# Two tree levels on smaller stationary tiles, and early homes for the last four weight slabs

**Profile.** One profiled execution on the slowest core, in us unless ns is written; L12 is line 12 of the kernel. 1 busy time (PEld: TensorE's weight loads), 2 busy tenths in 40 slices (PEclk: granted clock), 3 DMA queues, 4 the chain that ended last, 5 costly groups with the idle time before them and its releaser, 6 DMA issues.

```text
span 301.6 us, 3864 instructions; the slowest of 8 cores (298.6 to 301.6 us)
## 1 busy us (share of the span) xinstructions
PE 294.5 (98%) x1538; PEld 251.0 (83%) x1538; DVE 199.7 (66%) x231; ACT 133.3 (44%) x159; POOL 1.3 (0%) x7
## 2 busy tenths in 40 slices
PE   8999999999999999999999999999999999999992
PEld 8788888888888888988888888888888888888861
DVE  0699879959997448466445767695566956523663
ACT  2998555231525525626545322433232450504563
POOL 0000000000000000001000000000000000000000
PEclk9999999999999999999999999999999999999999
DMA  6994473422056364384474322454451709440361
GB/s 134 314 312 158 163 190 103 137 73 72 0 127 206 101 195 141 108 230 143 148 234 130 125 76 72 136 193 69 154 147 62 202 9 239 166 154 2 90 189 70
DMA packets 12833, 42.00 MB, mean 139 GB/s; under 512 B 1552, under 2 KB 2832, under 8 KB 12816
## 3 DMA queue, kind: packets, MB, share of 16 engines
q1 hardware_dynamic: 12528, 41.24, 45.6%
q10 hardware_dynamic: 288, 0.52, 0.9%
HBM read 41.23 MB, written 0.52 MB: 138 GB/s over the span
## 4 chain that ended last, share of the span: by engine, by line
PE 91%; DMA 5%; ACT 1%; DVE 1%; issue 0%; SPq 0%; ACTq 0%
PE BW L870 29%; PE BZ L848 11%; PE BZ L892 7%; PE BY L1014 4%; PE BX L939 4%; PE BY L967 4%; PE BX L905 4%; PE BX L803 4%; PE BX L848 4%; PE BY L803 4%; PE BW L848 4%; PE BW L803 4%; PE BX L892 4%; DMA kT<-w_units 3%; DMA F_own<-w_first 2%; PE BY L957 2%
## 5 line engine op out<-in xcount | busy, mean ns | idle before, releaser
L530 DVE TENSOR_TENSOR w_lo<-w_raw,w_hi 128x1024 fp32r<-128x1024 f32 x52 | 63.2, 1223 | 49.5 <-ACT w_hi L356 48.4
L356 ACT ACTIVATE w_hi<-w_raw 128x1024 fp32r<-128x1024 f32 x52 | 55.1, 1060 | 43.1 <-DMA w_raw<-w_units 10.4
L870 PE MATMUL BW<-v_hi,h_hi 128*128 128x512 f32 x128 | 51.8, 405 | 0.0
L870 PE MATMUL BW<-v_lo,h_hi 128*128 128x512 f32 x128 | 50.0, 391 | 0.0
L870 PE MATMUL BW<-v_hi,h_lo 128*128 128x512 f32 x128 | 49.9, 390 | 0.0
L409 ACT ACTIVATE v_pre<-BW,rin 128x512 f32<-128x512 f32 x14 | 9.7, 691 | 61.2 <-PE BW L870 61.2
L870 PEld LDWEIGHTS BW<-v_lo,h_hi 128*128 128x128 f32 x128 | 24.0, 188 | 5.3
L870 PEld LDWEIGHTS BW<-v_hi,h_lo 128*128 128x128 f32 x128 | 24.1, 189 | 4.4
L870 PEld LDWEIGHTS BW<-v_hi,h_hi 128*128 128x128 f32 x128 | 24.1, 188 | 4.2
L390 ACT ACTIVATE FS<-FS 128x1024 f32<-128x1024 f32 x8 | 8.5, 1063 | 19.7 <-DVE FS L581 19.5
L591 DVE TENSOR_TENSOR_SCAN FS<-FS,zero 128x896 f32<-128x896 f32 x8 | 16.2, 2020 | 0.3
(11 more groups left out here) (193 smaller groups left out, 538.5 us busy)
## 6 DMA issues: line engine op xcount, KB each, us to landing
w_raw<-w_units SPq DMA_DIRECT2D x60, 512.0 KB, 4.7
rinB<-gains SPq DMA_DIRECT2D x3, 512.0 KB, 6.9
kT<-w_units SPq DMA_DIRECT2D x3, 512.0 KB, 8.9
w_raw<-w_first SPq DMA_DIRECT2D x7, 192.0 KB, 11.2
kT<-x_t SPq DMA_DIRECT2D x2, 512.0 KB, 9.2
v_own<-x_t SPq DMA_DIRECT2D x1, 512.0 KB, 11.8
S<-x_t SPq DMA_DIRECT2D x1, 512.0 KB, 11.0
Q<-x_t SPq DMA_DIRECT2D x1, 512.0 KB, 12.5
```

Source lines behind the costliest of these rows:

```text
L356: act.activation(split_target(unit, w_hi, v_hi), raw(n), ACT.Copy).then_inc(hi_ready, 1)
L530: dve.tensor_tensor(split_target(unit, w_lo, v_lo), raw(n), split_target(unit, w_hi, v_hi).bitcast(f32), ALU.subtract).then_inc(lo_ready, 1)
L870: mm = pe.matmul(BW[:, t % 2 * HALF:(t % 2 + 1) * HALF], x[:, k, tile], w[:, cols], start=(k == 0 and i == 0), stop=(k == KT - 1 and i == ...
```

**Old kernel.**

- time, median of 3 runs: 303.96 us (303.73 to 304.43)
- time of the profiled execution: 303.36 us, its span 301.6 us
- spans of the 8 cores: 298.6 to 301.6 us
- granted TensorE clock, mean of a core: 0.995 to 1.000
- PE busy: 294.5 us (98%)
- DVE busy, ACT busy: 199.7 us (66%), 133.3 us (44%)
- DMA queue of the slabs: 41.24 MB, 45.6% of 16 engines
- chain of waits, by engine: PE 91%, DMA 5%, ACT 1%, DVE 1%
- mask copies of the tree on DVE (L686): 7, mean 895 ns
- loads into `kT` (3, 512 KB each): 8.9 us from issue to landing, median

**Computes.**

```python
f = lb + (1.0 - lb) * sigmoid(f_logit)
S_t = diag(f_t) S_{t-1} + k_t v_t^T ;  o_t = S_t^T q_t      # k = 1 - f, 8 heads of 128
rec = rmsnorm_per_head(o) * rec_norm_g ;  y_rec = rec * silu(rec_gate)
y = concatenate([y_pool, y_rec], axis=-1)
x = x + einsum('bte,ed->btd', y, w_out)                     # w_out: 2048 x 1024
out = rmsnorm(x, final_norm_g)
```

**Modification.** The levels m = 32 and m = 64 multiply, for each pair of blocks, the m keys of the second block with the m queries of the first: at m = 32 two products a head with 32 stationary columns, at m = 64 one with 64. At m = 64 the masked copy on DVE becomes a plain copy of half the partitions. The last four slabs, not three, get homes outside `w_raw`: `OUT[12]` in `FS[0]`, the others in column pieces of `kT`, 256 columns of each of its four heads. Their loads are issued between the earlier ones, each after a wait that its home is free. Near the start, the reciprocal that gives `rin` stands ahead of one slab split on DVE.

```diff
-LATE = SPLIT_AT[OUT[13]]
+LATE = SPLIT_AT[OUT[12]]
...
         def raw(n):
-            if n >= LATE:
-                return kT_flat[:, (n - LATE) * KT * P:(n - LATE + 1) * KT * P]
+            if n > LATE:
+                return kT[:, :, (n - LATE - 1) * 2 * P:(n - LATE) * 2 * P]
+            if n == LATE:
+                return FS[0][:]
             return w_raw[:, n % RAW * KT * P:(n % RAW + 1) * KT * P]
...
+            def load_late(i):
+                home, source = raw(LATE + i), w_units[LATE + i]
+                sp.dma_start(home, source.rearrange("p (h n) -> p h n", h=GROUP) if i else source).then_inc(late_loaded[i], 16)
...
                 elif n >= LATE:
-                    sp.wait_ge(s_done, 2 * PT)
+                    continue
...
+                if unit == OUT[7]:
+                    sp.wait_ge(f_turned, 7)
+                    load_late(0)
+                if unit in (OUT[8], OUT[9], OUT[11]):
+                    late = {OUT[8]: 1, OUT[9]: 2, OUT[11]: 3}[unit]
+                    sp.wait_ge(s_done, PT + 2 * late)
+                    load_late(late)
...
-            split(EARLY[3])
             dve.wait_ge(rms_ready, 1)
             dve.reciprocal(rin[:], rms[:]).then_inc(rin_ready, 1)
+            split(EARLY[3])
...
-                dve.copy_predicated(dst, mask.bitcast(u32).to_broadcast(list(dst.shape)),
-                                    T1.rearrange("p (h n m) -> p h n m", h=HEADS, m=m)).then_inc(at_ready, 1)
+                if 2 * m == P:
+                    dve.tensor_copy(dst[m:P], T1[m:P].rearrange("p (h n m) -> p h n m", h=HEADS, m=m)).then_inc(at_ready, 1)
+                else:
+                    dve.copy_predicated(dst, mask.bitcast(u32).to_broadcast(list(dst.shape)),
+                                        T1.rearrange("p (h n m) -> p h n m", h=HEADS, m=m)).then_inc(at_ready, 1)
...
                     for h in range(HEADS):
-                        q = pair_half(Q[:, h * P:(h + 1) * P], m, 0)
-                        mm = pe.matmul(T1[:, h * P // 2:(h + 1) * P // 2], K[:, h * P:(h + 1) * P], q, start=True, stop=True)
+                        if m >= TILED:
+                            for n in range(P // (2 * m)):
+                                c, keys = h * P + 2 * n * m, slice(2 * n * m + m, 2 * (n + 1) * m)
+                                mm = pe.matmul(T1[keys, h * P // 2 + n * m:h * P // 2 + (n + 1) * m], K[:, c + m:c + 2 * m], Q[:, c:c + m],
+                                               start=True, stop=True)
+                        else:
+                            q = pair_half(Q[:, h * P:(h + 1) * P], m, 0)
+                            mm = pe.matmul(T1[:, h * P // 2:(h + 1) * P // 2], K[:, h * P:(h + 1) * P], q, start=True, stop=True)
```

More of the change, by code:

```diff
@@ L15 @@
 FIRST = 3
+TILED = 32
 RING = 3
@@ L107 @@
 SPLIT_AT = {unit: n for n, unit in enumerate(SPLITS)}
-LATE = SPLIT_AT[OUT[13]]
-assert SPLITS[LATE:] == OUT[13:]
+LATE = SPLIT_AT[OUT[12]]
+assert SPLITS[LATE:] == OUT[12:]
 def build_program(nc, x_t, x_own, w_first0, w_first, w_units, gains, ident_in, masks_in, rcount_in, out_ap):
@@ L206, in build_program @@
         w_loaded = [sem(f"w_loaded{i}") for i in range(RAW)]
-        late_loaded = [sem(f"late_loaded{i}") for i in range(3)]
+        late_loaded = [sem(f"late_loaded{i}") for i in range(4)]
         gain_loaded = sem("gain_loaded")
@@ L239, in raw, with like_raw @@
         def raw(n):
-            if n >= LATE:
-                return kT_flat[:, (n - LATE) * KT * P:(n - LATE + 1) * KT * P]
+            if n > LATE:
+                return kT[:, :, (n - LATE - 1) * 2 * P:(n - LATE) * 2 * P]
+            if n == LATE:
+                return FS[0][:]
             return w_raw[:, n % RAW * KT * P:(n % RAW + 1) * KT * P]
+        def like_raw(target, n):
+            return target.rearrange("p (h n) -> p h n", h=GROUP) if n > LATE else target
         def split_target(unit, ring, values):
@@ L312, in _ @@
                     sp.dma_start(tok[:], x_own).then_inc(xres_loaded, 16)
-                sp.dma_start(raw(n), w_units[n]).then_inc(late_loaded[n - LATE] if n >= LATE else w_loaded[n % RAW], 16)
+                sp.dma_start(raw(n), w_units[n]).then_inc(w_loaded[n % RAW], 16)
+                if unit == OUT[7]:
[5 more added lines that the diff above has]
+                    load_late(late)
             sp.wait_ge(fin_ready[1], 1)
@@ L355, in split @@
                     act.wait_ge(a_done, (3, 6, 8)[unit[2] - 1])
-                act.activation(split_target(unit, w_hi, v_hi), raw(n), ACT.Copy).then_inc(hi_ready, 1)
+                act.activation(like_raw(split_target(unit, w_hi, v_hi), n), raw(n), ACT.Copy).then_inc(hi_ready, 1)
             act.dma_start(X[0][:, 0:HALF], x_t[0][:, 0:HALF]).then_inc(x_half_loaded, 16)
@@ L529, in split @@
                 dve.wait_ge(hi_ready, n + 1)
-                dve.tensor_tensor(split_target(unit, w_lo, v_lo), raw(n), split_target(unit, w_hi, v_hi).bitcast(f32),
+                dve.tensor_tensor(like_raw(split_target(unit, w_lo, v_lo), n), raw(n), like_raw(split_target(unit, w_hi, v_hi), n).bitcast(f32),
                                   ALU.subtract).then_inc(lo_ready, 1)
```

**Outcome.** The kernel now needs 0.64% less time.

| | before | after |
|---|---|---|
| time, median | 303.9 us (303.73 to 304.43, 4 runs) | 302.21 us (301.34 to 302.33, 4 runs) |
| profiled execution, its span | 303.36 us, 301.6 us | 302.33 us, 300.5 us |
| slowest core | core 3 | core 7 |
| PE busy, instructions | 294.5 us, 1538 | 293.2 us, 1554 |

The ratio is 0.9936, with a 95% interval of 0.992 to 0.9952: 1.7 us less. The span fell by only about 1 us in the profiled pair, but the slowest core is another one, and the two are not alike. Core 3 alone went from 301.6 to 299.3 us. So the traces are compared core by core, in three stages: the start (up to the first product of head 3), the middle (from there to the first transposes of y) and the tail (from there to the last product).

A forecast was written before the change was run, and what follows sets the result against it. PE, busy 98% of the span, was taken to bound the kernel. 303.96 less 1.2 (levels) and 1.4 (tail) gave 301.4, stated as 301.5 us because other cores may have smaller holes; 8 in 10 between 300.5 and 302.8.

The forecast's parts named there:

- 128 stationary columns set the pace: Tree levels: 64 moving columns take 108 ns an instruction, 128 take 111, so the stationary columns were taken to set the time.
- m = 64 takes half: Tree level m = 64: with 64 stationary columns about 54 ns an instruction, 0.9 us in all, a gain of 0.8 us.
- m = 32 has a floor of 35 to 50 ns: Tree level m = 32: 32 quarter-size instructions, expected no faster than 35 to 50 ns each, gain counted as 0.4 us.
- The two levels together: Tree levels m = 32 and m = 64 on PE: 1.2 us less in sum, counting in full unless DVE falls behind.
- the tail gives 1.4 us: End of the kernel: with the last slabs loaded early, all three PE waits behind late splits close, 1.4 us less.
- The holes: PE idle times in the tail from late loads and splits: about 0.5 us for h_lo, 0.47 for w_hi, 0.50 for w_lo.
- nothing at the start: Start: the earlier reciprocal brings PE sooner to head 3, where it waits for ACT's copy of rinB anyhow; no gain.
- The feared slower kernel: Small products cost PE 108 ns regardless of size and the tail closes by half: 305.0 us; chance of slower 0.04.

**Why the prediction was right, and where its sizes were off.**

The forecast was 301.5 us, 2.4 us less; the kernel took 302.21 us, 1.7 us less than 303.9. The direction held and both parts of the change did what was said of them, but the terms were mis-sized, one mechanism in the levels was missed, and what the tail adds to the time was put too high.

- **The main cause** is PE's shorter time in the two tree levels. With the level edits alone, on another chip, the kernel took 301.25 us beside 302.84, and with the whole change 301.15 us. The stretch from head 3 to the transposes of y, in which the levels lie, shrank by 1.45 us on every core.
- **Forecast: 128 stationary columns set the pace, so m = 64 takes half, 54 ns an instruction, and gives 0.8 us.** The pace came close, at 58 ns from one instruction to the next, but getting into and out of the level added 0.14 us to 16 such steps: 1.07 us instead of 1.73, or 67 ns an instruction, and the products behind the level lost 0.15 us. It gave 0.51 us. That the stationary columns set the pace holds for 128 of them, 111 to 112 ns with 128 or 64 moving. With 64 moving it no longer shows: 64 stationary columns took 58 ns and 32 took 56, so with 64 moving, halving the 128 once gives nearly all there is.
- **Forecast: m = 32 has a floor of 35 to 50 ns and gives 0.4 us.** This missed most: 32 instructions took 20 ns each, 0.63 us, and gave 0.97 us net. No row stood behind the floor, and it took the products as coming one behind the other. They go in turn to two groups of 32 columns and overlap; with the same products grouped so that eight to one group follow each other, the level took 1.03 us, 32 ns each. Had they come so in the change, the gain would have been 0.57 us. The Trainium skill says in "TensorEngine Tiling (Array Packing)", section Key Properties, that different tiles can load weights and multiply in parallel; the runs with the order changed agree, 0.63 against 1.03 us. The Trainium skill has in the same page, section Instruction Overhead, about 60 cycles for each matmul, by which an estimate at 2.4 GHz would be 25 ns; the trace has 32 ns within one group of columns but 20 ns over the level in turn, and the measurement decides.
- **The two levels together**: forecast 1.2 us, measured 1.45. The sum looks better than its terms: m = 64 was put 0.3 us too high and m = 32 0.55 us too low, and that they partly cancelled was luck.
- **Forecast: the tail gives 1.4 us.** This is the term that made the sum too large. The holes closed as described, on every core, and on the core from which they were read the tail lost 1.32 us. (The three were read as about 0.5, 0.47 and 0.50 us, which add up to 1.47 and not to 1.4; they are idle times of the weight loads, of which the first row has 0.73.) But the time is that of the slowest core. Four of eight cores had no hole, and with the holes of the others taken off the trace before, its slowest cores would have ended at 300.3 us in place of 301.6, 1.3 us less. With the slabs' new homes alone the kernel took 302.0 us beside 302.84, so they gave 0.84 us; added to the levels they gave another 0.1 us, which the runs cannot tell from nothing.
- **Forecast: nothing at the start.** For the earlier reciprocal this held: 5.90 to 5.93 us from the transposes of the squares to head 3 became 5.86 to 5.89, and PE still waits there for ACT's copy of rinB. But the forecast also took the slowest core to reach head 3 as early as before, and here the missing 0.7 us lie as far as the traces show it: 42.98 us before and 44.56 after in the first pair, and on the other chip 43.48 us with the whole change and 42.93 with the slabs alone, while the middle and the tail had their full gain on every core. The changed work comes later than that, and why the start was later is open.
- **A clock that was not foreseen.** In the first trace after, cores 6 and 7 had a granted clock of 0.81 between 16 and 26 us; core 7 lost an estimated 1.4 us by it and was the slowest with 300.5 us, and the slowest core without it ended at 299.3. In the other three runs of that chip these two cores had mean clocks of 0.987 to 0.991 and were the last as well. So there it took a part of the gain. On another chip no core showed it (mean clocks of 0.994 and more), and the ratio was the same, 0.9934 against 0.9936, so a gain of only 1.7 us comes about without it too.
- **The feared slower kernel**, of 305.0 us, in which a small product costs a full 108 ns, did not come: 20 and 67 ns.

**What to carry to other kernels.**

Where only some of the stationary columns are used, load only these (down to the number of moving columns, below which nothing was gained here), and order small products so that neighbours write different groups of columns: the order alone was worth 0.4 us of 1.03 at 32x32 and 0.7 of 1.71 at 32x64. Before a hole in the slowest core's trace is booked as a gain, look at all cores and at all stages: the time can gain no more than what lies above the next core, and if the cores reach a stage up to 2 us apart, another core can be late for a reason of its own. And a load whose home is free long ahead should not stand in the queue behind one that waits for a buffer.

**What the runs showed of the hardware that was not expected.**

- f32 products in succession to one group of columns, time of the level over its instructions: 32x32 (stationary columns x moving columns) 32 ns an instruction, 32x64 53 ns, 64x64 67 ns, 128x64 108 ns, 128x128 111 ns. In turn to two groups: 32x32 20 ns, 32x64 32 ns. From start to start within one group, without the run-in, it is 32, 56, 58, 112 and 111 ns: the larger of the two numbers of columns fits all five. In turn, two instructions start in each such step, one for each group.
- The granted clock of two cores out of eight was 0.81 for some 10 us while PE was busy all through, and then 1.00 again; in one kernel on one chip, and not in the same kernel on another.
- Around a level with a narrower stationary tile, the products behind it take 0.13 to 0.15 us longer than behind a full one (2.95 for 2.82 us, 4.33 for 4.18). The Trainium skill says in "TensorEngine Tiling (Array Packing)", Key Properties, that a change of the tiling mode drains the engine; the trace fits that, with this price, though no run here separates a drain from another cause.
- A plain copy of half the partitions was little cheaper on DVE than the masked copy of all: 0.69 us for 64x512, and the masked copies at these two levels took 0.73 to 0.75 us for 128x512.
